# The last output tile of an encoder layer: computed in two halves, with a plain store in place of an accumulating one

## What was changed

It treats tile 16 apart. After the first bank's 24 matmuls TensorE raises a semaphore, and ScalarE squares those 512 columns beside the matmuls of the second bank; VectorE turns that sum into a bias and multiplies the first half by the gain. The second half is squared after the last matmul, and the sum of both halves enters through the Ln's bias. The tile's x is loaded from y into SBUF by SyncE ahead of stage b; VectorE multiplies by the factor and adds that residual, in two operations of 512 columns, and SyncE stores each half with a plain DMA. GpSimd's accumulating store of this tile is left out.

```diff
+    smz = sb("smz", [128, 4])
     xio = sb("xio", [128, NXI + NXO, D])
...
+    res, fin = xio[:, NXI + 1, :], xio[:, NXI + 2, :]
...
         sp.dma_start(out=gp2[:, :], in_=bc_d[:, BC_GP2:BC_GP2 + D]).then_inc(m_gp2, 16)
 
+        sp.wait_ge(m_xs[0], 16 * 6)
+        sp.wait_ge(m_xs[1], 16 * 6)
+        sp.wait_ge(m_xs[2], 16 * 5)
+        sp.dma_start(out=res, in_=y_d[ROW[16], :, :]).then_inc(m_yr, 16)
+
         sp.wait_ge(p_up, 144)
...
+        for h in range(2):
+            sp.wait_ge(v_zo, h + 1)
+            sp.dma_start(out=y_d[ROW[16], :, 512 * h:512 * h + 512], in_=fin[:, 512 * h:512 * h + 512]).then_inc(m_yo, 16)
...
-        sp.wait_ge(m_ya[0], 16 * 9)
+        sp.wait_ge(m_yo, 32)
+        sp.wait_ge(m_ya[0], 16 * 8)
...
     def pool_c(h):
...
+            if ci == 16:
+                continue
...
     def pe_c(h):
...
+                if nh == 0 and ci == 16:
+                    m.then_inc(p_dh, 1)
             m.then_inc(p_dn, 1)
...
+    def act_last():
+
+        act.wait_ge(p_dh, 1)
+        act.wait_ge(a_sf, 16)
+        act.activation(out=junk2[:, 0:512], in_=B[6][:, :], func=AF.Square, accum_out=smz[:, 0:1]).then_inc(a_z0, 1)
+        act.wait_ge(p_dn, 17)
+        act.activation(out=junk2[:, 512:1024], in_=B[7][:, :], func=AF.Square, accum_out=smz[:, 1:2]).then_inc(a_z1, 1)
+        act.wait_ge(a_z1, 1)
+        act.wait_ge(v_zb, 1)
+        act.activation(out=smz[:, 3:4], in_=smz[:, 1:2], func=AF.Ln, scale=1.0 / D, bias=smz[:, 2:3]).then_inc(a_zl, 1)
+        act.wait_ge(a_zl, 1)
+        act.activation(out=smz[:, 3:4], in_=smz[:, 3:4], func=AF.Exp, scale=-0.5).then_inc(a_zr, 1)
...
+    def dve_last():
+
+        dve.wait_ge(a_z0, 1)
+        dve.tensor_scalar(out=smz[:, 2:3], in0=smz[:, 0:1], scalar1=1.0 / D, scalar2=EPS, op0=ALU.mult, op1=ALU.add).then_inc(v_zb, 1)
+        for h in range(2):
+            if h == 0:
+                dve.wait_ge(p_dh, 1)
+            else:
+                dve.wait_ge(p_dn, 17)
+                dve.wait_ge(a_z1, 1)
+            dve.tensor_tensor(out=fin[:, 512 * h:512 * h + 512], in0=B[6 + h][:, :], in1=gp2[:, 512 * h:512 * h + 512],
+                              op=ALU.mult).then_inc(v_zt, 1)
+        dve.wait_ge(a_zr, 1)
+        dve.wait_ge(m_yr, 16)
+        for h in range(2):
+            dve.wait_ge(v_zt, h + 1)
+            dve.scalar_tensor_tensor(out=fin[:, 512 * h:512 * h + 512], in0=fin[:, 512 * h:512 * h + 512], scalar=smz[:, 3:4],
+                                     in1=res[:, 512 * h:512 * h + 512], op0=ALU.mult, op1=ALU.add).then_inc(v_zo, 1)
```

More of the change, by code:

```diff
@@ L247, in _build @@
         "v_halo", "p_up", "a_st", "a_t0", "v_ft", "v_fs", "a_ge", "l_g", "l_gs")]
+    p_dh, a_z0, v_zb, v_zt, a_z1, a_zl, a_zr, v_zo, m_yr, m_yo = [S(n) for n in (
+        "p_dh", "a_z0", "v_zb", "v_zt", "a_z1", "a_zl", "a_zr", "v_zo", "m_yr", "m_yo")]
     p_dn, a_sf, a_lf, a_rf, v_t2 = [S(n) for n in ("p_dn", "a_sf", "a_lf", "a_rf", "v_t2")]
@@ L1502, in act_c @@
                 act.wait_ge(v_xn, 34)
+            if ci == 16:
+                act_last()
+                continue
             act.wait_ge(p_dn, ci + 1)
@@ L2047, in dve_c @@
             bank = (6, 4)[ci % 2]
+            if ci == 16:
+                dve_last()
+                continue
             dve.wait_ge(a_rf, ci + 1)
```

## What the kernel has to compute

```python
def rmsnorm(x, g):
    xf = x.astype(jnp.float32)
    y = xf * lax.rsqrt(jnp.mean(xf * xf, axis=-1, keepdims=True) + EPS) * g.astype(jnp.float32)
    return y.astype(x.dtype)

    ...
    x = x + rmsnorm(mix, g_post1)
    hn2 = rmsnorm(x, g_pre2)
    up = hn2 @ w_up
    upc, new_ffn = causal_dwconv(up, ffn_prev, w_conv_f, b_conv_f)
    f = (jax.nn.gelu(upc[..., :D_FF]) * upc[..., D_FF:]) @ w_down
    x = x + rmsnorm(f, g_post2)
```

## The kernel as it stood

| what | value |
|---|---|
| median of 3 runs | 844.53 us (843.98 to 846.15) |
| profiled execution, its own time | 842.36 us |
| its span (slowest core, core 6) | 841.3 us |
| spans of the 8 cores | 833.8 to 841.3 us |
| mean granted TensorE clock, cores | 0.979 to 0.987 |
| busy: PE, DVE, ACT, POOL | 92%, 68%, 61%, 29% |
| chain that ended last, by engine | PE 70%, DVE 9%, issue 8%, DMA 6%, ACT 5%, POOL 1% |
| last slice of 21 us, busy tenths of PE | 5 |

### Profiler output for the unedited kernel

One profiled execution on the slowest core, in us unless ns is written; L12 is line 12 of the kernel. 1 busy time (PEld: TensorE's weight loads), 2 busy tenths in 40 slices (PEclk: granted clock), 3 DMA queues, 4 the chain that ended last, 5 costly groups with the idle time before them and its releaser, 6 DMA issues.

```text
span 841.3 us, 15771 instructions; the slowest of 8 cores (833.8 to 841.3 us)
## 1 busy us (share of the span) xinstructions
PE 771.6 (92%) x4822; PEld 439.8 (52%) x4822; DVE 575.3 (68%) x1007; ACT 517.1 (61%) x995; POOL 241.2 (29%) x303
## 2 busy tenths in 40 slices
PE   1979899898977987999999999999999999999995
PEld 0334444444444544666666444467777677644442
DVE  3579999999997786888888211178888888821111
ACT  3189898898887898677777211176776766721111
POOL 3200203004031233455554200034444444410000
PEclk9979999999998999999999999999999999999998
DMA  7992253433564767878775663334344343204333
GB/s 184 173 216 66 76 138 90 119 82 102 111 128 103 149 107 121 188 126 138 134 132 101 139 124 51 50 51 71 56 77 68 60 77 65 38 16 67 51 51 50
DMA packets 31747, 83.00 MB, mean 99 GB/s; under 512 B 11952, under 2 KB 12720, under 8 KB 30768
## 3 DMA queue, kind: packets, MB, share of 16 engines
q0 software_dynamic: 15216, 56.14, 41.0%
q1 hardware_dynamic: 16448, 25.85, 9.9%
HBM read 99.67 MB, written 20.62 MB: 143 GB/s over the span
## 4 chain that ended last, share of the span: by engine, by line
PE 70%; DVE 9%; issue 8%; DMA 6%; ACT 5%; POOL 1%; DVEq 0%; ACTq 0%; SPq 0%; POOLq 0%
PE ps L1002 36%; PE ps L1036 21%; PE ps L662 5%; PE ps L742 3%; DMA sb_xio<-x 3%; PE ps L1006 3%; DMA sb_r<-w_in 2%; DMA h<-sb_hn2T 2%; DVE sb_arena L1731 1%; DVE sb_arena L1560 1%; DVE sb_arena L1633 1%; PE ps L673 1%; DVE sb_xio L1739 1%; DVE sb_sm L1583 1%; DVE sb_hn2T L1578 1%
## 5 line engine op out<-in xcount | busy, mean ns | idle before, releaser
L1002 PE MATMUL ps<-sb_hn2T,sb_xio 128*128 128x343 bf16 (+1 forms) x2304 | 350.8, 311 | 5.2 <-DVE sb_arena L2025 3.1
L2025 DVE SCALAR_TENSOR_TENSOR sb_arena<-ps,sb_cst,sb_arena 128x341 f32<-128x341 f32 (+2 forms) x576 | 303.5, 591 | 53.5 <-ACT sb_arena L1486 53.4
L1002 PEld LDWEIGHTS ps<-sb_hn2T,sb_xio 128*128 128x128 bf16 x2304 | 222.5, 98 | 117.5 <-issue 6.8
L1486 ACT ACTIVATE sb_arena<-ps,sb_cst 128x341 f32<-128x341 f32 (+2 forms) x288 | 186.4, 654 | 76.8 <-PE ps L1002 51.2
L512 POOL TENSOR_TENSOR sb_arena<-sb_arena 128x342 bf16<-128x342 f32 x144 | 131.2, 915 | 203.5 <-ACT sb_arena L1460 173.1
L1036 PE MATMUL ps<-sb_r,sb_arena 128*128 128x512 bf16 x816 | 176.4, 379 | 0.0
L1036 PEld LDWEIGHTS ps<-sb_r,sb_arena 128*128 128x128 bf16 x816 | 79.8, 98 | 95.9
L2051 DVE SCALAR_TENSOR_TENSOR sb_bc<-ps,sb_smf,sb_bc 128x1024 f32<-128x1024 f32 x17 | 21.8, 1284 | 155.4 <-ACT sb_smf L1513 155.4
L1508 ACT ACTIVATE sb_xio<-ps 128x1024 bf16<-128x1024 f32 x17 | 17.4, 1024 | 142.8 <-PE ps L1036 142.8
L662 PE MATMUL ps<-sb_arena,sb_r 128*128 128x512 bf16 (+1 forms) x480 | 99.3, 363 | 2.6 <-DVE sb_arena L1571 1.5
L1460 ACT ACTIVATE sb_arena<-sb_arena 128x342 f32<-128x342 f32 x144 | 70.9, 496 | 2.5 <-DVE sb_arena L2025 2.4
(11 more groups left out here) (120 smaller groups left out, 638.7 us busy)
## 6 DMA issues: line engine op xcount, KB each, us to landing
sb_xio<-w_up POOLq DMA_DIRECT2D x48, 512.0 KB, 5.8
sb_xio<-x SPq DMA_DIRECT2D x17, 512.0 KB, 7.6
sb_xio<-x POOLq DMA_DIRECT2D x17, 512.0 KB, 6.1
y<-sb_xio SPq DMA_DIRECT2D x17, 512.0 KB, 3.7
y<-sb_bc POOLq DMA_DIRECT2D x17, 512.0 KB, 5.4
sb_r<-w_down POOLq DMA_DIRECT2D x12, 512.0 KB, 7.5
sb_r<-w_in POOLq DMA_DIRECT2D x4, 1024.0 KB, 19.3
h<-sb_hn2T SPq DMA_DIRECT2D x9, 256.0 KB, 3.3
```

Of the source, the lines that this page charges most:

```text
L1002: m = pe.matmul(bk[:, 0:n + 2], lhsT=wup[j % 3][:, kt, hb * 128:(hb + 1) * 128], rhs=hn2T[:, kt, t0:t0 + n + 2], start=(kt == 0), stop=(kt ...
L1486: act.activation(out=acc[:, 0:nq], in_=B[BANK[u] + i][:, 0:nq], func=AF.Identity, scale=C("wcf", 1, cc * 3), bias=C("bcf", 1, cc)).then_in ...
L2025: dve.scalar_tensor_tensor(out=acc[:, 0:nq], in0=bk[:, tap:tap + nq], scalar=C("wcf", 1, cc * 3 + tap), in1=acc[:, 0:nq], op0=ALU.mult, op ...
```

## A guess before measuring

The prediction took the last tile's chain, alone after TensorE's last matmul, to set the end: 835.2 + 0.1 + 2.9 = 838.2 against 841.3 us, some 3.1 us earlier; 844.5 less that gives 841.4 us, range 839.5 to 843.6.

## On the chip

Change in run time: -0.34%.

The kernel with the change takes 842.01 us (median of 7 runs, 840.06 to 843.41), the kernel before 844.53 us (7 runs, 843.28 to 846.15). The ratio is 0.9966, with a 95% interval of 0.9951 to 0.9981: faster by 2.9 us, between 1.6 and 4.1. The forecast was 841.4 us, in a range of 839.5 to 843.6.

A forecast was written before the change was run, and what follows sets the result against it.

The forecast's parts named there:

- The arithmetic ends when it ended before, and gains nothing: Last tile's chain after TensorE's last matmul: despite the half square, VectorE's three operations end at 835.2 us, as before.
- The gain is in the store: End of the last tile: GpSimd's half microsecond before issue goes, and a plain 256 KB store replaces 5.55 us; 3.1 us earlier.
- A plain store of 256 KB takes 2.9 us: Last half tile's store: 2.9 us on idle queues, after rows of 3.3 us for that size and 1.8 for 168 KB.
- The residual's load comes early and off the path: The 512 KB load was taken as off the path, unless it falls where TensorE waits for weights.
- the rival, at 6 us: Near the up-projection's start, the load or shifted memory holds up weights some 6 us, making 847.5 us; slower given 0.07.
- The forecast of the gain, 3.1 us: Whole kernel: end some 3.1 us earlier, just above 0.3% of 844.5; faster by over 0.3% given 0.60.

## Afterwards

### Why the prediction was right, and where two of its terms were off

The main cause of the measured gain is the plain store. After TensorE's last matmul nothing overlaps, so every microsecond there counts. From the last square to the end of the core passed 9.14 us before (mean of the eight cores) and 5.43 us with the change: 3.71 us less. Runs that changed one thing at a time split it. With the last store made plain but left on GpSimd this tail was 6.69 us, so the addition in DRAM cost 2.45. With the plain store issued by SyncE it was 5.98, so the issue by GpSimd cost another 0.71. The rest, 0.55 us, is what the squares in two halves give together with the store that goes out in two. Only the plain store by SyncE, without any halving, made the kernel 0.9959 times as long (0.9943 to 0.9975); only the halved squares with the accumulating store 0.9993 (0.9979 to 1.0008), with a tail of 8.92 us. The runs with a plain store and no halving leave the residual out of the last tile, so they show what the store costs and not a kernel to use.

Point by point:

- "The arithmetic ends when it ended before, and gains nothing": held. 3.16 us from the last square to the last result before, 3.07 with the change. The square with its accumulator read took 0.68 in place of 1.12 us, 0.44 less. Of that 0.22 went between it and VectorE's last operations (0.98 in place of 0.76 us) and 0.13 in these (1.41 us for the two additions, in place of 1.28 for the one product).
- "The gain is in the store": held, and is shown by the runs above.
- "A plain store of 256 KB takes 2.9 us": mis-sized. From the second issue (0.07 us after the last result) to the end it took 2.3 us. The guess leaned on stores of the same size that took 3.3 us. These ran in the mixer, among other traffic, and the store of 168 KB that took 1.8 us in the quieter down-projection was the better guide; that the traffic makes the difference wasn't tested for stores. So the tail gained 3.7 us and not 3.1.
- "The residual's load comes early and off the path", and so at no cost in the sum: this step failed, by how much stays open. The load of 512 KB is issued at 349.6 us on the slowest core, as the up-projection's weights stream in, and landed in 11.3 us; the weight tiles of those 30 us landed in 8.2 us in place of 6.1. Four such loads in the kernel before cost a ratio of 1.0039 (1.0027 to 1.0052), 3.3 us: TensorE waited 4.6 us for weights on the slowest core, and then TensorE's granted clock was at half for some 3.4 us. One such load alone cost 1.0016 (1.0003 to 1.0029), 0.3 to 2.4 us, but the trace of that kernel shows no more waiting for weights than before (0.5 us per core against 0.6), nor the lower clock. The prediction named this way as the rival, at 6 us; even four loads cost about half of that.
- The forecast of the gain, 3.1 us, came near the 2.9 measured (1.6 to 4.1) in part by luck: the store was put 0.6 us too dear and the load at nothing. A load of some 0.8 us, a quarter of what four cost, would close the sum, 3.7 - 0.8 = 2.9, but no run shows that size for one load, and the 3.7 us of the tail alone also lie in the measured interval.

The two profiles by themselves mislead: the span after is 842.4 us, that before 841.3. The down-projections take 366.4 us in both and the tail is shorter, but the mixer ended 3.5 us later in this one execution (311.4 against 307.9 us), ahead of anything the change adds. In six other variants of the kernel it ended at 308.9 to 309.6, so this is the scatter of single executions or something that no run here isolates.

The Trainium skill, page "DMA: Bandwidth & Descriptors", section "Anatomy of one DMA — SWDGE (gpsimd) path", fits a transfer issued by GpSimd as 2.0 us plus its bytes at 436 GB/s; for 512 KB that makes an estimate of 3.2 us. The plain store by GpSimd, 2.9 us from issue to the end of the core, is near it, 0.3 us under; the accumulating one, 5.55 us, lies far above it. The same page, in the section "SWDGE vs HWDGE vs iDMA", gives accumulation to GpSimd and plain transfers to SyncE or ScalarE, and by that the addition had to move to VectorE before the store could leave GpSimd. No run here tried an addition from another engine than GpSimd. Once the store was plain, moving it to SyncE took 0.71 us off the tail: SyncE issued it 0.09 us after the product, GpSimd 0.58.

What stays open: with the residual loaded late, in the second half's down-projection, the kernel took 839.11 us, a ratio of 0.9941 (0.9918 to 0.9964). The tail's 3.8 us explains 0.9955 of it, inside the interval; whether the rest is more than scatter wasn't settled, and the interval overlaps that of the change, so a gain from moving the load isn't shown. What one early load costs stays open between 0.3 and 2.4 us, by the times of the kernel before with the load alone.

### What to carry to other kernels

In this kernel an accumulating store lies hidden while the next tile's matmuls go on, but behind the last matmul it is the longest piece, 5.55 of 9.3 us: load the operand ahead, add on a vector engine, and store plain from SyncE. Prefer to put that early load where the DMA queues have room (it landed in 3.4 us there), not where weights are streaming to TensorE (11.3 us): a transfer that nothing waits for can still hold up those that TensorE waits for, as four such loads did here, and behind those waits came a stretch at the lower clock. Don't divide the cost of four by four to get that of one. And take a store's price from rows with the same traffic around it, and compare two profiles stretch by stretch, since their spans may differ by more than the change is worth.

### What the runs showed of the hardware

- A store of 512 KB with addition in DRAM took 5.55 us from issue to the end of the core, the same store plain 2.9 us from the same engine: the accumulation nearly doubles it. GpSimd's issue was 0.86 us with the addition and 0.56 without.
- Of two plain stores of 256 KB issued 0.65 us apart, the second was done 2.3 us after its issue; one plain store of 512 KB needed 2.7 us. From the last issue to the end, halving the last store gave 0.4 us, no more.
- The same load of 512 KB took 11.3 us among weight loads and 3.4 us in the down-projection's quieter stretch.
- With four such loads among the weight loads TensorE stood still for 3.28 us, from 359.03 to 362.31 us on the slowest core. Its granted clock then fell from 2.4 to 1.2 GHz at about 363.6 us and was back at about 367.0. This cost about 1.7 us on top of the wait; a mean clock of 0.94 between 345 and 375 us, 1.00 in all the other kernels, is seen on all eight cores.
